# Three changes of order in a hybrid encoder layer: V loads, second Fourier steps, and the output stage's first splits

**Profile.** One profiled execution on the slowest core, in us unless ns is written; L12 is line 12 of the kernel. 1 busy time (PEld: TensorE's weight loads), 2 busy tenths in 40 slices (PEclk: granted clock), 3 DMA queues, 4 the chain that ended last, 5 costly groups with the idle time before them and its releaser, 6 DMA issues.

```text
span 1059.0 us, 21042 instructions; the slowest of 8 cores (1040.8 to 1059.0 us)
## 1 busy us (share of the span) xinstructions
PE 980.2 (93%) x8506; PEld 830.7 (78%) x8506; DVE 443.2 (42%) x1376; ACT 440.3 (42%) x980; POOL 176.5 (17%) x239
## 2 busy tenths in 40 slices
PE   4999999999999999999899989998979888866998
PEld 2888888888888888888677778987868767754786
DVE  4722313232232223224554331104658756647771
ACT  5533323233233322333564442214768757654330
POOL 0000000000000000000123332212565655410000
PEclk9999999999999999999999998878889989887999
DMA  7655354552544333535976646354788779558652
GB/s 231 182 160 164 98 154 111 154 150 83 174 125 130 120 99 114 158 94 161 269 222 217 217 146 166 105 174 138 210 218 217 248 212 253 145 145 238 192 183 69
DMA packets 131804, 175.93 MB, mean 166 GB/s; under 512 B 12027, under 2 KB 95035, under 8 KB 131708
## 3 DMA queue, kind: packets, MB, share of 16 engines
q1 hardware_dynamic: 124796, 153.62, 49.4%
q0 software_dynamic: 6912, 20.98, 6.9%
HBM read 123.65 MB, written 50.91 MB: 165 GB/s over the span
## 4 chain that ended last, share of the span: by engine, by line
PE 81%; DMA 6%; DVE 4%; issue 4%; ACT 2%; SPq 1%; POOL 1%; ACTq 0%; POOLq 0%; DVEq 0%
PE p_ps L590 51%; PE a_ps_o L1376 7%; PE out_ps_y L1602 7%; PE a_ps_s L1337 5%; PE a_ps_t L1355 4%; PE p_ps_f L634 3%; DMA p_stage<-w_in 2%; PE p_ps_t L604 2%; DVE p_w_lo L934 2%; DVE p_x_lo L884 1%; DMA scratch_o<-a_o 1%; PE p_ps_f L618 1%; ACT p_x_hi L719 1%; DMA scratch_g<-p_g_out 1%; DMA p_x_t<-x_t 1%
## 5 line engine op out<-in xcount | busy, mean ns | idle before, releaser
L590 PE MATMUL p_ps<-p_w_hi,p_x_hi 128*128 128x512 f32 (+1 forms) x1016 | 376.9, 371 | 19.0 <-DVE p_w_lo L934 17.7
L590 PE MATMUL p_ps<-p_w_lo,p_x_hi 128*128 128x512 f32 (+1 forms) x1016 | 369.9, 364 | 0.0
L590 PE MATMUL p_ps<-p_w_hi,p_x_lo 128*128 128x512 f32 (+1 forms) x1016 | 369.7, 364 | 0.0
L590 PEld LDWEIGHTS p_ps<-p_w_hi,p_x_hi 128*128 128x128 f32 x1016 | 197.5, 194 | 54.4 <-issue 22.1
L590 PEld LDWEIGHTS p_ps<-p_w_hi,p_x_lo 128*128 128x128 f32 x1016 | 196.7, 194 | 30.2
L590 PEld LDWEIGHTS p_ps<-p_w_lo,p_x_hi 128*128 128x128 f32 x1016 | 197.5, 194 | 27.7
L1403 ACT ACTIVATE a_p<-a_p,a_o 128x192 f32<-128x192 f32 (+1 forms) x276 | 102.0, 440 | 33.3 <-DVE a_o L1450 33.3
L732 ACT ACTIVATE p_head_rows<-p_ps 128x512 f32<-128x512 f32 (+1 forms) x58 | 28.4, 490 | 208.9 <-PE p_ps L590 208.9
L897 DVE TENSOR_REDUCE p_sums<-p_head_rows 128x12 f32<-128x768 f32 x30 | 28.6, 953 | 187.2 <-ACT p_head_rows L732 186.8
L884 DVE TENSOR_TENSOR p_x_lo<-p_x_t,p_x_hi 128x1024 fp32r<-128x1024 f32 x39 | 47.7, 1222 | 131.8 <-ACT p_x_hi L719 131.5
L386 POOL DMA_DIRECT2D p_f_rows<-scratch_u x32 | 16.4, 523 | 513.2 <-DMA scratch_u<-p_u 489.9
(11 more groups left out here) (125 smaller groups left out, 1169.5 us busy)
## 6 DMA issues: line engine op xcount, KB each, us to landing
p_x_t<-x_t SPq DMA_DIRECT2D x39, 512.0 KB, 4.3
p_x_rows<-x_rows SPq DMA_DIRECT2D x39, 512.0 KB, 5.2
p_stage<-w_in SPq DMA_DIRECT2D x20, 512.0 KB, 7.2
a_k<-scratch_k SPq DMA_DIRECT2D x24, 360.0 KB, 6.6
scratch_k<-p_head_rows SPq DMA_DIRECT2D x22, 384.0 KB, 3.1
out_o<-scratch_o SPq DMA_DIRECT2D x21, 396.0 KB, 7.1
scratch_g<-p_g_out POOLq DMA_DIRECT2D x32, 256.0 KB, 3.0
a_v_low<-scratch_v SPq DMA_DIRECT2D x12, 520.0 KB
```

Of the source, the lines that this page charges most:

```text
L590: ins = pe.matmul(bank(c, j)[:, 0:WIDTH[c]], a[s][:, k, :], b[c][:, k, :], start=(k == 0 and n == 0), stop=(k == KC - 1 and n == 2))
```

**Old kernel.**

| what | value |
|---|---|
| time, median of 3 runs | 1063.28 us (1060.95 to 1067.01) |
| profiled execution, its own time | 1060.78 us |
| its span (slowest core, core 4) | 1059.0 us |
| spans of the 8 cores | 1040.8 to 1059.0 us |
| TensorE / its weight loads / VectorE / ScalarE / GpSimd busy on core 4 | 93% / 78% / 42% / 42% / 17% |
| mean granted TensorE clock, all cores | 0.947 (core 4) to 0.966 |
| own jobs with second steps, core 4 | 640 to 731 us |
| attention, core 4 | 745 to 944 us |

**Task.**

```
h = rmsnorm(x);  q, k, v, g_attn, u, g_four = split(h @ w_in)
for (window, dil) in ((128,1), (512,4), (2048,16)):        # 12 heads of 64
    o_d, lse_d = banded attention, keys strided by dil, bias from the true distance
attn = sum_d softmax_d(lse_d) * o_d * silu(g_attn)
four = Re(DFT over positions and 64 group channels of u) @ w_four * silu(g_four)
y    = x + concat[attn, four] @ w_out                       # 4096 + 2048 rows, 1024 wide, f32
```

**Modification.** In the attention stage SyncE issues the loads of the next pair's V of dilation 0 behind the group of dilation 1, and those of dilations 1 and 2 behind the group of dilation 2; before, each stood behind its own group. In the projection, second steps are no longer issued in a row behind their product but one at a time inside the next product, behind its k = 1, 3, 5 and 7; the table's numbers of second steps per product change. In the output stage the mixing is cut into `shares` (the weights) and `mixed` (the sums); tile 1's split stands ahead of the loop, that is, ahead of tile 2's shares and mixing, and tile 1's shares stand ahead of tile 0's split.

```diff
-              4: ((0, 1), (2, 2)), 5: ((0, 2), (1, 2), (3, 2), (2, 2)), 6: ((0, 3), (1, 3))}
+              4: ((0, 1), (2, 3)), 5: ((0, 3), (1, 1), (3, 2), (2, 3)), 6: ((0, 4),)}
...
-            def product(j, c):
+            def product(j, c, seconds=()):
...
-                ins.then_inc(mm_done[c], 1)
+                    if k == KC - 1:
+                        ins.then_inc(mm_done[c], 1)
+                    if k % 2 and k // 2 < len(seconds):
+                        transform("second", seconds[k // 2])
...
+            waiting = ()
             for j in range(2, JOBS):
                 pe.wait_ge(lo_done, j + 1)
                 for c in order(j):
-                    product(j, c)
+                    product(j, c, waiting)
+                    steps = FILL.get((j - FIRST_OWN, c), ())
+                    waiting = tuple(i for kind, i in steps if kind == "second")
...
                     if is_own(j):
-                        for kind, i in FILL.get((j - FIRST_OWN, c), ()):
-                            transform(kind, i)
+                        for kind, i in steps:
+                            if kind != "second":
+                                transform(kind, i)
...
                         load_bias(pair + 1, d)
-                        load_values(pair + 1, d)
+                        for loaded in ((), (0,), (1, 2))[d]:
+                            load_values(pair + 1, loaded)
...
         def _(act):                      # output stage, ScalarE
             def step(t, s):
...
-                if not last(t):
+                if not last(t) and t:
                     split(t + 1, 1 - s)
             weights(0)
             first_term(0, 0)
+            weights(1)
             split(0, 0)
-            weights(1)
             first_term(1, 1)
+            split(1, 1)
             tiles(step)
...
         def _(dve):                      # output stage, VectorE; shares() is the first half of the old mixed()
             def step(t, s):
                 if not late(t):
+                    shares(t + 2, s)
                     mixed(t + 2, s)
                 add_x(t, s, 0)
-                if not last(t):
+                if not last(t) and t:
                     split(t + 1, 1 - s)
                 add_x(t, s, 1)
+            shares(0, 0)
             mixed(0, 0)
+            dve.wait_ge(acc_done, 1)
+            shares(1, 1)
             split(0, 0)
             mixed(1, 1)
+            split(1, 1)
             tiles(step)
```

More of the change, by code:

```diff
@@ L1502, in combine @@
     LOADS = n_d + 2
-    LINKS = 11
     first = lambda t: t == 0
@@ L1653, in _, with link, shares @@
         def _(dve):
[L1654 to L1663, removed]
+            links = [0]
+            def link(ins):
+                links[0] += 1
+                ins.then_inc(chain, 1)
+                dve.wait_ge(chain, links[0])
+            def shares(t, s):
                 dve.wait_ge(rows_in[s], (t // 2 + 1) * 16 * LOADS)
@@ L1667, in mixed @@
                 low = o[s][:, :, :, LOW_AT:]
-                heads = lambda i: o[s][:, i, :, 1:1 + PW].rearrange("p a (e w) -> p a e w", w=HD)
                 first_low = least[:, 0, :].rearrange("p (a e) -> p a e", e=2)
@@ L1684, in mixed @@
                                   ALU.mult).then_inc(share_done, 1)
+            def mixed(t, s):
+                heads = lambda i: o[s][:, i, :, 1:1 + PW].rearrange("p a (e w) -> p a e w", w=HD)
                 dve.wait_ge(share_done, t + 1)
@@ L1694, in mixed @@
                 dve.tensor_tensor(mix[s][:, 0:DA], term[0][:], gate[s][:, 0:DA], ALU.mult).then_inc(mix_done, 1)
-                assert at[0] == LINKS
             def split(t, s):
```

**Effect.** Run time went up by 0.68%.

The changed kernel took 1069.66 us (median of 11 runs) where the kernel before, beside it, took 1062.12 us: ratio 1.0068, 95% interval 1.0046 to 1.0090, so 0.7% slower. Two of the eleven runs (1127.7 and 1147.7 us) were disturbed, with the cores of one die at a lower granted clock; such runs, here and in the experiments, are in no ratio.

The account below looks back on a forecast made before the run. TensorE was taken to bound the own jobs, losing time to its clock. On core 4, 18 + 4 - 1 = 21 us gained; counted as 18 us from 1063.3 us, giving 1045 us, range 1036 to 1058 us.

Parts of the forecast that it names:

- the V loads land 3.6 to 7.2 us after issue ... I count 1 us lost.: Attention: V loads issued one group later, dilation 0's arriving close to their first use; 1 us lost.
- I expect the clock to hold: Projection: dense product between single second steps keeps TensorE's clock up; about 18 us less on core 4, perhaps 8 to 12 elsewhere.
- The 18 us forecast for core 4: Projection on core 4: gain expected from single second steps, with the clock holding and bank copies hidden; about 18 us.
- The two terms of 13 and 5 us: Projection: today's losses, some 13 us of slow products after small matmuls, some 5 us of copy waits and slow second steps.
- TensorE never stands idle in the own jobs: Own jobs: TensorE bounds them, never idle there; what it loses, it loses to its clock.
- 18 us from 1063.3 us: Whole kernel: core 4 gains 21 us, other cores, up to 1056.5 us, gain less, so 18 us counted.
- So I count 4 us: Output stage: tile 1's split wait of 3.6 us goes, a following product speeds up, tile 2's split comes under pressure; 4 us gained.
- The rival named in the prediction: Projection: thinned second steps keep the clock down, products stretch from 37 to about 67 us, kernel about 1072 us; slower: chance 0.08.

**Why the prediction was wrong.**

The forecast was 1045 us, 18 us faster; the kernel became 7.5 us slower (1062.12 to 1069.66 us). The main cause is the V load of dilation 0 (stride 16, the first of the three groups of a pair): issued one group later, it lands after its first use, once in each of five pairs. With all V loads put back behind their own groups the time was 1052.86 us.

**The step that failed: "the V loads land 3.6 to 7.2 us after issue ... I count 1 us lost."** TensorE waited 26.5 to 32.2 us a core for this V. With the three V loads put back behind their own groups, and all else as changed, the time fell from 1069.66 to 1052.86 us: the late V costs 16.8 us, not 1. With only dilation 0's put back it was 1056.2 us (six runs, 1052.3 to 1061.9). With dilation 0's V alone made late in the kernel before, the time rose from 1062.14 to 1082.84 us. The row that the 3.6 to 7.2 us came from times only dilation 2's loads. In the view of DMA issues of the kernel before, only two of V's sizes have a time to landing behind them:

```profile
a_v_low<-scratch_v SPq DMA_DIRECT2D x12, 520.0 KB
...
a_v_high<-scratch_v SPq DMA_DIRECT2D x6, 471.2 KB
...
a_v_low<-scratch_v SPq DMA_DIRECT2D x6, 455.0 KB, 5.3
...
a_v_low<-scratch_v SPq DMA_DIRECT2D x6, 260.0 KB
a_v_high<-scratch_v SPq DMA_DIRECT2D x6, 211.2 KB
...
a_v_low<-scratch_v SPq DMA_DIRECT2D x6, 32.5 KB, 5.8
```

Dilation 0's V is four loads of 520, 471.2, 260 and 211.2 KB, 1,462 KB in all, three times dilation 2's 487.5 KB, and the two sizes that carry a time are dilation 2's. In the changed kernel it took 10.4 to 14.1 us on core 5 from the last of its four issues. Its lead had been two groups and became one. The trace of before had what was needed: the group of dilation 1 ended at 802.0 us, the V loads behind it were issued from 805.4 us on, four of them take some 2 us to issue, and dilation 0's next weighing came at 812.3 us. That leaves 4.9 us, less than the 5.3 us of even dilation 2's load. A lead has to be set against the load's own landing time. Nor does a time to landing stay when the loads move: for dilation 2's loads in the changed kernel, where they follow dilation 1's in one bunch, the row that read 3.6/5.6/7.2 is, on core 5:

```profile
DMA to landing us min/median/max: 7.2/10.3/13.1
```

The Trainium skill's page "DMA: Bandwidth & Descriptors", in "Queues, rings and completion order", says that on each DMA engine the descriptors of one issuing engine's queue are consumed in ring order. The trace fits that: the four loads were issued behind an output store, a piece of `w_out` and two bias loads on SyncE's queue. No run here separates the work ahead in the queue from the transfer itself.

The attention stage grew by 18.8 us a core, less than the 29.2 us of waits for V, as the waits called "issue", for which the profile shows no releaser, fell from 20.7 to 9.1 us. The clock adds little on balance: on core 5 the 64 weighings behind each wait took 3.49 to 3.74 us instead of 2.02, 8.2 us over the five, but the kernel before has slow stretches of its own (3.03 to 3.59 us on core 4 for 64 weighings behind some "issue" waits), and all TensorE work of the stage is busy only 2.1 us longer (171.7 to 173.8 us a core).

**"I expect the clock to hold" in the Fourier steps: right.** Singly between quarters of products the second steps run at a granted clock of 1.00 (before 0.76), and the stage takes 74.8 us on all cores instead of 83.2 to 94.5 us. The 18 us forecast for core 4, the slowest of before, were 19.7 us there, and 8.4 us on the quickest. The two terms of 13 and 5 us are smaller than their rows, which give 51.3 - 37.0 = 14.3 and 34.3 - 28 = 6.3 us. That TensorE never stands idle in the own jobs holds for this stretch alone: at the first steps ahead of it, core 4 waited 4.5 us for ScalarE.

**"18 us from 1063.3 us" on the metric: mis-sized.** The Fourier part alone gained 8.6 us (1062.14 to 1053.57 us). The sum took the gain of the stage as a gain of the kernel and did not ask what the next stage waits for. Attention's first copy is held until SyncE's stores of q, the Fourier rows and the gates have landed; TensorE, done earlier, waited 5.9 to 8.3 us a core for it with the Fourier part alone, where before it had waited 2.3 to 2.4 us for ScalarE's exponents and copy, and the gap to the first weighing grew from 12.9 to 19.6 us. With those stores issued ahead of the first pair's V the wait moved to that V, 6.2 to 8.3 us, and the gap stayed.

**"So I count 4 us" for the output stage: near.** From the last weighing to the end the mean core needs 112.1 us instead of 115.8 us; between two kernels that differ by this part alone it is 111.9 against 116.8 us. TensorE's wait for tile 1's split, 3.6 to 5.3 us a core before, is gone; as foreseen, tile 2's came under pressure and is waited for 1.0 to 3.4 us. In the time of the slowest core the part can't be seen (1053.57 and 1052.86 us).

The rival named in the prediction, a clock kept down by thinly spread steps that stretch the products to 67 us, did not occur: they were busy 39.1 us. The slower outcome came from the term that was waved through with 1 us. In the times of the slowest core the three parts are 8.6 us gained by the Fourier steps, 0.7 us, within the noise, by the output stage, and 16.8 us lost by the V loads.

**What to carry to other kernels.**

Before a load is moved later, take its own time from the first issue to landing and the time of its first use, and subtract; a view's landing time belongs only to the sizes that it stands behind and to the order of issue that it was read in, and a fourfold load of three times the bytes is another case. When a stage gets shorter, look up what the next stage's first instruction waits for: here half of 13 us went to stores that had mostly been hidden. Small matmuls that pulled TensorE's clock down in pairs and triples cost it nothing here once they stood one by one between dense ones.

**What the runs showed of the hardware.**

Sixteen second steps of 1.7 us each, with at least 1.4 us of dense matmuls between them, left the granted clock at 1.00 on all eight cores, where pairs and triples of them had brought it to 0.62 to 0.81 in the products behind on core 4. Waits for data did the opposite: behind one of 5.9 us, 64 weighings took 3.73 us instead of 2.02 us, at a granted clock of 0.50. The Trainium skill's page "TensorE: Matmul & The Clock Gate", in "What's actually happening", names two clock levels, 1.2 and 2.4 GHz; the trace agrees, with granted clocks of 0.50 and 1.00 in these two stretches and 3.73 / 2.02 = 1.85, near the factor of two.

Late V also took 11.6 us a core out of waits that the profile calls "issue" (20.7 to 9.1 us), in which no engine or DMA that it shows was the releaser; with the loads put back they returned (22.5 us). The traces' DMA packets tell more: in the kernel before, the changed one and the one with the loads put back, each of the 245 "issue" waits over 0.5 us in the attention stage, on all cores, ends 1.1 to 1.9 us behind the end of a 16 KB packet on the queue that the page lists as "q8 instruction", and only 33 or 34 such packets fall into the stage of a core, one in some 6 us. So they look like waits of TensorE for its next instructions. That is read from the times alone, and why fewer of them stand in the kernel with late V was not tried.
